# Input projection of a decoder layer: first weights behind the first rows, keys of two groups before values of two groups

## The diff under test

The order of TensorE's work becomes keys of group 0, keys of group 1, values of group 0, values of group 1, and from group 2 on keys and values by turns as before. So the sums of squares of group 2 move from the key units of group 1 to the value units of group 0, with ScalarE's squares and root. GpSimd asks for the first weight chunk only when the third quarter of the first rows has landed, and SyncE asks for the second group's rows only when six weight chunks have. The stores and row loads of SyncE follow the new order of units.

```diff
--- before.py
+++ after.py
@@ -20,6 +20,8 @@
 SCALE = float(128 ** -0.5)
 
 GA = [("p", 0, 384, 1), ("p", 384, 384, 0), ("p", 768, 256, 2), ("m", 0, 384, 0), ("m", 384, 384, 1), ("m", 768, 260, 2), ("mem", 0, 256, 3)]
+
+A_SEQ = [("K", 0), ("K", 1), ("V", 0), ("V", 1)] + [(w, g) for g in range(2, 7) for w in "KV"]
 GROUPS = [(0, 384), (384, 768), (768, 1028)]
 
 GP = [(0, 256), (256, 512), (512, 768), (768, 1028)]
@@ -343,14 +345,15 @@
         self.unit = {}
         self.owner = []
         add = self.add_unit
-        for g, (src, lo, n, hb) in enumerate(GA):
-            mem = src == "mem"
-            for i in range(4 if mem else 8):
-                add(("K", g, i), "D" if i < 2 and not mem else "A")
-            if g == 5:
-                add(("VS",), "A")
-            for half in range(1 if mem else 2):
-                for t in range(n // 128):
+        for what, g in A_SEQ:
+            mem = GA[g][0] == "mem"
+            if what == "K":
+                for i in range(4 if mem else 8):
+                    add(("K", g, i), "D" if i < 2 and not mem else "A")
+                if g == 5:
+                    add(("VS",), "A")
+            else:
+                for half, t in self.v_units(g):
                     add(("V", g, half, t), "A")
         for ct in range(8):
             for gi in range(3):
@@ -447,6 +450,9 @@
             if h in (1, 2, 3, 4):
                 self.batches.append(dict(kind="s", s=h - 1))
 
+    def v_units(self, g):
+        return [(half, t) for half in range(1 if GA[g][0] == "mem" else 2) for t in range(GA[g][2] // 128)]
+
 
     WO_Y = (0, 1, 0, 0)
     XO_Y = (1, 1, 0, 1)
@@ -640,17 +646,19 @@
         pe.wait_ge(*self.d_cb())
         for q in range(4):
             self.pe_stat(("a", 0), q, self.sq[q % 2], 384)
-        for g, (src, lo, n, hb) in enumerate(GA):
-            mem = src == "mem"
-            for i in range(4 if mem else 8):
-                self.pe_k_unit(g, i)
-                if g + 1 < 7 and i >= 4:
-                    self.pe_stat(("a", g + 1), i - 4, self.sq[i % 2], GA[g + 1][2])
-            if g == 5:
-                self.pe_v_samples()
-            for half in range(1 if mem else 2):
-                for t in range(n // 128):
+        for what, g in A_SEQ:
+            if what == "K":
+                for i in range(4 if GA[g][0] == "mem" else 8):
+                    self.pe_k_unit(g, i)
+                    if g not in (1, 6) and i >= 4:
+                        self.pe_stat(("a", g + 1), i - 4, self.sq[i % 2], GA[g + 1][2])
+                if g == 5:
+                    self.pe_v_samples()
+            else:
+                for k, (half, t) in enumerate(self.v_units(g)):
                     self.pe_v_unit(g, half, t)
+                    if g == 0 and k >= 2:
+                        self.pe_stat(("a", 2), k - 2, self.sq[k % 2], GA[2][2])
 
     def pe_map(self, g):
 
@@ -1092,20 +1100,25 @@
         for q in range(4):
             self.act_squares(0, q)
         self.act_proj_root(0)
-        for g, (src, lo, n, hb) in enumerate(GA):
-            mem = src == "mem"
-            for i in range(0 if mem else 2, 4 if mem else 8):
-                if g + 1 < 7 and i in (2, 3, 5, 6):
-                    self.act_squares(g + 1, (2, 3, 5, 6).index(i))
-                self.act_k(g, i)
-            if g + 1 < 7:
-                self.act_proj_root(g + 1)
-            if g == 5:
-                act.wait_ge(*self.mm("VS"))
-                act.activation(out=self.vsT[:, :], in_=self.bk(("VS",))[:, 0:32], func=AF.Copy).then_inc(self.evA.up(self.unit[("VS",)]), 1)
-            for half in range(1 if mem else 2):
-                for t in range(n // 128):
+        for what, g in A_SEQ:
+            if what == "K":
+                mem = GA[g][0] == "mem"
+                for i in range(0 if mem else 2, 4 if mem else 8):
+                    if g not in (1, 6) and i in (2, 3, 5, 6):
+                        self.act_squares(g + 1, (2, 3, 5, 6).index(i))
+                    self.act_k(g, i)
+                if g not in (1, 6):
+                    self.act_proj_root(g + 1)
+                if g == 5:
+                    act.wait_ge(*self.mm("VS"))
+                    act.activation(out=self.vsT[:, :], in_=self.bk(("VS",))[:, 0:32], func=AF.Copy).then_inc(self.evA.up(self.unit[("VS",)]), 1)
+            else:
+                for k, (half, t) in enumerate(self.v_units(g)):
+                    if g == 0 and k in (0, 1, 3, 4):
+                        self.act_squares(2, (0, 1, 3, 4).index(k))
                     self.act_v(g, half, t)
+                if g == 0:
+                    self.act_proj_root(2)
 
     def act_pool(self):
         act = self.nc.scalar
@@ -1768,6 +1781,8 @@
     def pool_proj(self):
         g = self.nc.gpsimd
         g.dma_start(out=self.cbt[:], in_=self.cbf).then_inc(self.d_cb.up(), 16)
+
+        g.wait_ge(*self.d_x[2](0, 2))
         for i in range(8):
             self.load_chunk(i, self.w_in_l[16 + i], "k")
         for i in range(8):
@@ -1922,11 +1937,17 @@
         for q in range(4):
             self.sp_x(0, q)
         self.sp_cs(0)
+
+        sp.wait_ge(*self.d_w[5]("k"))
         for q in range(4):
             self.sp_x(1, q)
         self.sp_cs(1)
-        for g, (src, lo, n, hb) in enumerate(GA):
-            mem = src == "mem"
+        for what, g in A_SEQ:
+            mem = GA[g][0] == "mem"
+            if what == "V":
+                for half, t in self.v_units(g):
+                    self.sp_v(g, half, t)
+                continue
             if g + 2 < 7:
                 for q in range(4):
                     sp.wait_ge(*self.hq("a", g, q))
@@ -1938,9 +1959,6 @@
             if g == 5:
                 sp.wait_ge(*self.evA(self.unit[("VS",)]))
                 sp.dma_start(out=self.o_vs, in_=self.vsT[:, :]).then_inc(self.d_vs.up(), 16)
-            for half in range(1 if mem else 2):
-                for t in range(n // 128):
-                    self.sp_v(g, half, t)
 
     def sp_pool(self):
         sp = self.nc.sync
```

## What the kernel has to compute

```python
def trunk_layer(x, pos, ...):
    h = rmsnorm(x, g_mix_pre)
    proj = jnp.einsum('ntd,de->nte', h, w_in)      # d = 2048, e = 4096
    u = proj[..., :POOL_WIDTH]
    q, k, v = [...]                                # 1024 columns each
    q = rope(q, pos)
    k = rope(k, pos)
...
def memory_kv(mem, g, w_kv):
    kv = jnp.einsum('nmd,de->nme', rmsnorm(mem, g), w_kv)
```

## The kernel as it stood

| | us |
|---|---|
| median of 3 runs | 1923.09 (1921.17 to 1924.01) |
| profiled execution, its own time | 1925.5 |
| its span on the slowest core | 1924.5 (cores: 1896.3 to 1924.5) |
| PE busy | 1627.9 (85%) |
| DVE, ACT busy | 672.3, 533.5 (35%, 28%) |
| DMA software queue, hardware queue, share of 16 engines' span | 33.2%, 21.2% |

### One profiled run, no edit

The page is one execution under the profiler, slowest core; times in us unless marked ns, Lnnn a source line. Parts: engine busy times, 40 slices in busy tenths (PEclk is TensorE's granted clock), DMA queues, the critical chain, the costliest instruction groups (busy, mean ns, idle before and its releaser), DMA issues.

```text
span 1924.5 us, 32122 instructions; the slowest of 8 cores (1896.3 to 1924.5 us)
## 1 busy us (share of the span) xinstructions
PE 1627.9 (85%) x11952; PEld 1116.2 (58%) x11952; DVE 672.3 (35%) x1372; ACT 533.5 (28%) x1016; POOL 67.7 (4%) x135
## 2 busy tenths in 40 slices
PE   0799996786459399883677999999999999999995
PEld 0356563453348388772545666666666666666654
DVE  0332222362023115451642044433334444333156
ACT  1223231100135234652643511122221112222211
POOL 1000002100100000000000000000000000000000
PEclk9999998897779699997888999999999999999997
DMA  9945449974797634459455543344334424433436
GB/s 185 229 129 161 146 117 183 177 53 115 133 202 155 108 67 115 126 125 199 105 141 114 109 88 72 61 88 88 61 72 88 82 56 83 88 69 64 127 93 177
DMA packets 127975, 224.01 MB, mean 116 GB/s; under 512 B 10320, under 2 KB 107600, under 8 KB 123472
## 3 DMA queue, kind: packets, MB, share of 16 engines
q0 software_dynamic: 17696, 113.97, 33.2%
q1 hardware_dynamic: 110128, 107.99, 21.2%
HBM read 290.36 MB, written 45.54 MB: 175 GB/s over the span
## 4 chain that ended last, share of the span: by engine, by line
PE 75%; DMA 10%; DVE 6%; SPq 3%; ACT 3%; issue 2%; another core or an unknown queue 2%; ACTq 0%; DVEq 0%; POOL 0%; POOLq 0%
PE bank L965 23%; PE bank L996 19%; PE bank L612 6%; PE bank L625 6%; PE bank L797 5%; PE bank L1010 4%; SPq L1972 3%; DMA x<-xp 3%; DMA xr<-xm 2%; PE bank L692 2%; PE bank L597 2%; PE bank L680 2%; PE bank L737 1%; DMA vbufB<-v_scr 1%
## 5 line engine op out<-in xcount | busy, mean ns | idle before, releaser
L965 PE MATMUL bank<-mixed,w 128*128 128x384 bf16 (+1 forms) x3072 | 454.0, 310 | 18.4 <-DVE mixed L1638 18.4
L965 PEld LDWEIGHTS bank<-mixed,w 128*128 128x128 bf16 x3072 | 300.5, 98 | 167.3 <-issue 21.4
L996 PE MATMUL bank<-hid,w 128*128 128x384 bf16 (+1 forms) x2496 | 364.7, 308 | 0.0
L996 PEld LDWEIGHTS bank<-hid,w 128*128 128x128 bf16 x2496 | 243.3, 97 | 119.4
L1731 DVE TENSOR_TENSOR YA<-YA,bank 128x384 f32<-128x384 f32 (+1 forms) x288 | 138.3, 508 | 408.0 <-PE bank L996 398.8
L1364 ACT ACTIVATE rl<-bank 128x384 f32<-128x384 f32 (+1 forms) x192 | 87.5, 455 | 585.8 <-PE bank L965 585.8
L1731 DVE TENSOR_TENSOR YB<-YB,bank 128x384 f32<-128x384 f32 (+1 forms) x288 | 138.4, 509 | 29.3 <-PE bank L996 20.0
L612 PE MATMUL bank<-hT,wall 128*128 128x384 bf16 (+2 forms) x832 | 127.9, 313 | 20.7 <-DVE hT L1426 20.7
L797 PE MATMUL bank<-mixed,wo 128*128 128x256 bf16 (+1 forms) x1024 | 119.9, 277 | 3.6 <-DVE mixed L1597 3.6
L625 PE MATMUL bank<-wall,hT 128*128 128x512 bf16 x544 | 120.2, 383 | 0.0
L612 PEld LDWEIGHTS bank<-hT,wall 128*128 128x128 bf16 x832 | 82.3, 99 | 63.2 <-issue 26.0
(11 more groups left out here) (148 smaller groups left out, 1259.0 us busy)
## 6 DMA issues: line engine op xcount, KB each, us to landing
w<-w_ff_l POOLq DMA_DIRECT2D x32, 2048.0 KB, 14.8
wall<-w_in_l POOLq DMA_DIRECT2D x32, 512.0 KB, 38.5
x_scr<-Y SPq DMA_DIRECT2D x24, 512.0 KB, 7.5
wo<-w_out_l POOLq DMA_DIRECT2D x16, 512.0 KB, 20.8
x<-xp SPq DMA_DIRECT2D x8, 768.0 KB, 39.7
x<-xm SPq DMA_DIRECT2D x8, 768.0 KB, 8.6
vbufA<-v_scr SPq DMA_DIRECT2D x6, 1024.0 KB, 15.5
vbufB<-v_scr SPq DMA_DIRECT2D x6, 1024.0 KB, 41.3
```

Of the source, the lines that this page charges most:

```text
L965: m = pe.matmul(out=bk[:, 0:hi - lo], lhsT=w[:, ft, c, :], rhs=self.mixed[:, c, lo:hi], start=(c == 0), stop=(c == 15))
L996: m = pe.matmul(out=bk[:, 0:hi - lo], lhsT=self.w2[k % 4][:, cc, dc * 128:(dc + 1) * 128], rhs=self.hid[j % 3][:, cc, lo:hi], start=(cc == ...
```

## Measured

New time over old: 1.0062, so slower.

| | before | after the change |
|---|---|---|
| median time, us | 1923.55 | 1937.59 |
| ratio, with 95% interval | | 1.0062 (1.0036 to 1.0089) |
| profiled execution, us | 1925.5 | 1930.14 |
| its span, slowest core | 1924.5 | 1929.1 |

The changed kernel is slower by 0.4 to 0.9%. The median times here are of all runs, and the ratios leave out the slow ones, in which the cores of one die show a lower granted clock; without the one such run of six the changed kernel's median is 1935.29 us, 11.7 above before. Timed again on a second chip its ratio was 1.0042 (1.0003 to 1.0081).

The account below looks back on a forecast made before the run. DMA bounds the start: store landing at 88 us, plus 2.05 to the root, about 2.2 to the first matmul and 7.8 for the unit, ends at 100.1 against 90.7; 9.4 us lost gives 1932 us, within 1920 to 1938.

Parts of the forecast that it names:

- The early start: Start of the kernel: first rows come forward, keys of group 0 start some 30 us earlier, but the bytes asked for stay.
- The wait for the store: ScalarE at the start: root of group 1 comes behind group 0's last two key units, which wait for the first one's store.
- the time at which that store lands: Store of group 0's first key unit, behind rows of groups 1 and 2 in its queue: put at 88 us, before 90.81.
- The way to the other side: Start: second rows served sooner, first stores landing at 72 us, 6.6 us won, 1916.5 us; faster was given 0.13.
- from the end of that wait to the first matmul: Start of group 1: 2.05 us from the store's landing to the root, then about 2.2 us to the first matmul.
- the first key unit: First key unit of group 1 on TensorE: needs 7.8 us instead of 2.6, so its end comes at 100.1 us.
- DMA has slack from 90 us on: Behind the start: nothing depends on the skipped hiding again, so the whole shift of 9.4 us goes through to the end.

## Review

### Why the prediction was right in direction, and its loss too small

The forecast was 1932 us, 9.4 above before, all of it lost in the start. Measured were 1937.59 us, by the ratio of 1.0062 a loss of about 12.

**Main cause.** The changed kernel starts its second group late, and is slower, because keys of group 1 now follow keys of group 0 with nothing between them. The rows of group 1 are scaled only once ScalarE has their root, and before, six value units (20.7 us of TensorE work) ran meanwhile. With the new order of units alone and the old requests, keys of group 2 began at 167.0 us on the median core, against 152.9 before and 166.4 with the whole change, and the time was 1.0071 of before (1.0038 to 1.0104). With the held-back requests alone and the old order of units they began at 151.2, and the time was 0.995 of before (0.9932 to 0.9968).

**The early start is worth almost nothing up to keys of group 2.** It was forecast that keys of group 0 would begin about 30 us earlier and that it wouldn't help, since the bytes asked for stay the same. That held: they began at 25.2 instead of 59.4, but the last quarter of group 1's rows was squared at 83.0 against 82.6 before. With the old order of units the early requests brought keys of group 2 forward by 1.7 us. DMA was busy until about 90 us in either case. TensorE used its head start on five key units and then stood still, since the sums of squares of group 1 are placed between key units. On the slowest core the six weights landed at 39.7 us, the rows of group 1 were asked for then, and their first two quarters were squared at 60.14 and 75.56: while weights were still under way a quarter took 15 us. From 40 to 60 us the weights' queue moved 2.82 MB and the rows' queue 0.88. Before, with weights under way too, the quarters of group 0 came 13 to 15 us apart. The Trainium skill, DMA: Bandwidth & Descriptors, section "Queues, rings and completion order", says that each DMA engine goes round-robin between the queues it has work for; the trace agrees, as both queues moved data in the same 20 us, and once the weights were done the last two quarters came 4.5 and 4.7 us apart.

**The wait for the store.** It was forecast that the root would stand behind the last two key units of group 0, and these behind the store of the first one. That held: ScalarE waited 9.60 us for it on the slowest core, and computing the root ahead of those two units brought keys of group 1 forward from 96.8 to 90.1 and keys of group 2 from 166.4 to 160.2. Putting the stores of the first two units ahead of group 2's rows released ScalarE at 88.1 instead of 92.4, so 4.3 us of the wait came from the store's place in the queue. The same page says in the same section that an engine consumes a ring's descriptors in order; these 4.3 us agree.

**The term that was mis-sized** is the time at which that store lands. It was put at 88 us, below the 90.81 that the trace of before showed on one core, although the argument itself was that the queues stay as full. On the median core ScalarE got past that wait at 91.4 before and 92.4 after, and on a second chip at 93.7 and 91.6. The way to the other side that the forecast allowed for, that this store lands at 72 us, falls with it. So keys of group 1 began at 96.8 and not at about 92.3, 4.5 us later than forecast. The rest of the sum stood: from the end of that wait to the first matmul it took 96.8 - 92.4 = 4.4 us (forecast 4.25). From there to keys of group 2 TensorE needed 64.0 us before (152.9 - 88.9) and took 69.6 (166.4 - 96.8), 5.6 more. Forecast were 5.2, all for the first key unit, which is paced by the scaling of its rows. On the slowest core its first twelve matmuls took 6.35 us where 2.0 would do at before's rate (13.20 us for 80), so this pacing cost 4.4 us; most of the rest is the clock's, as follows. In all 13.5 us were lost at that point, where 9.4 were forecast.

**TensorE's clock** added a little of it. Here are windows of the slowest core after the change: start and end, length, busy us and number of instructions of matmuls, weight loads, VectorE, ScalarE and GpSimd, then the granted clock, DMA's share and GB/s.

```profile
60.00:80.00 20.00, 8.39 (x30) 3.91 (x31) 0.00 (x0) 4.11 (x5) 0.00 (x0) 0.59 1.00 217
80.00:100.00 20.00, 5.96 (x36) 3.16 (x34) 2.02 (x4) 5.30 (x7) 0.00 (x0) 0.75 0.82 222
100.00:120.00 20.00, 17.64 (x83) 8.83 (x84) 9.61 (x19) 1.02 (x3) 0.00 (x0) 0.74 0.70 218
120.00:140.00 20.00, 20.00 (x108) 10.37 (x107) 0.00 (x0) 6.56 (x10) 0.00 (x0) 1.00 0.17 59
```

TensorE stood still from 44.6 to 61.8 us and was busy for 8.39 us between 60 and 80. There the granted clock is 0.59 on average, so mostly its lower level, 1.2 GHz, and a window at the full 2.4 GHz comes again only behind the first keys of group 1. The 116 matmuls from 106.68 took 20.96 us, where at before's rate (13.20 us for 80) they take 19.1, so the clock cost 1.8 us on this core. The Trainium skill, TensorE: Matmul & The Clock Gate, section "Part 1: The HAM clock gate", has the array's clock halved when it has been idle; the granted clock of 0.59 behind that idle time agrees. One row is not borne out by its matmuls: before the change the granted clock is 1.00 in the first 60 us, yet the four matmuls of a sum of squares took 1.44 us there and 0.81 later:

```profile
53.79 1.44 PE L597 MATMUL bank<-sq,cbt 128*128 128x384 bf16 x4 [12.31 <-ACT sq L1048]
77.70 0.81 PE L597 MATMUL bank<-sq,cbt 128*128 128x384 bf16 x4
```

**The step that doesn't hold** is that DMA has slack from 90 us on and the shift therefore goes through to the end as it is. On the slowest core of before DMA's share is 0.88 from 260 to 420 us, and TensorE waits 14.87 us for the scaled rows of the memory tokens, behind a store that takes 22.61:

```profile
295.46 22.61 DMA o_v<-vst
```

```profile
321.13 7.25 PE L612 MATMUL bank<-hT,wall 128*128 128x256 bf16 x52 [14.87 <-DVE hT L1426]
```

The shift is whole, 13.7 us, where keys of the memory tokens begin (305.2 us before, 318.9 after), and 8.9 where attention begins (498.6 and 507.5). On a second chip 12.9 us became 3.7. But it can grow too: with the new order of units alone 14.1 us at keys of group 2 became 19.1 at attention. Attention itself then took 188 us on the median core before and 171 after in the traced executions, and differs by up to 30 us between cores of one execution. From the output projection to the end the median core took 1235.1 and 1230.3 us. So a single trace doesn't tell what of a late start arrives at the end, and why it shrinks or grows between was not tried.

The totals don't tell either. The change lost 0.62% on one chip (about 12 us, interval 7 to 17) and 0.42% on the other (about 8 us, interval 0.6 to 16), so the forecast 9.4 and the 13.5 lost in the start lie in both intervals. On a third chip two edits of the changed kernel show a late start that doesn't reach the total. With the root ahead of the last two key units keys of group 2 were 7.3 us late, with the stores ahead of group 2's rows 10.5, and yet the times were 0.9994 (0.9971 to 1.0016) and 1.0001 (0.9983 to 1.002) of before, at most 3 and 4 us slower. On the same chip the held-back requests alone gained 0.5%, about 10 us, with keys of group 2 only 1.7 us earlier, and the new order of units alone lost 0.71%, about 14 us. An estimate from these: if the held-back requests gain some 8 us behind keys of group 2, all four times come out within their intervals. The change would then lose 5.5 us, less than the 7 to 17 of the first chip; no trace here shows that gain, and the change itself was not timed on the third chip.

That 9.4 came near the measured loss is therefore partly luck: the start lost 4 us more than forecast, and what happened behind it, between 9 us won back and 5 more lost by the start of attention, was not in the sum.

### What to carry to other kernels

Before work is reordered, ask of each unit what it hides: a stage that looks like work of equal rank may be the only cover for a root, a scaling and a store. When full queues bound the start, as here, an earlier first transfer moves only the first stage; look at when the last one needed lands, and at what is computed in order behind the wait for a buffer's store.

### What was not expected of the hardware

The start is the same on the two chips on which it was measured for both kernels to within 1 us (K2 at 152.9 and 153.2 before, 166.4 and 166.1 after), while the kernel before took 1923.6 and 1926.6 us on these and 1939.0 on a third chip. A difference of half a per cent can only be read against runs on the same chip; the start of an early stage could be read across these two, but attention began 3.2 us earlier for the changed kernel on the second chip and 2.0 later for the kernel before.

SyncE itself is held while the queues are full: its first four requests for rows took 4.63 us to issue on the slowest core after the change, and the four of group 1, with weights under way, 16.87 us.

```profile
1.51 4.63 SPq L1897 DMA_DIRECT2D x<-xp  x4
39.73 16.87 SPq L1897 DMA_DIRECT2D x<-xp  x4
```
